# Two products' order and a sum of squares at the change of sub-layer, in a four-layer decoder step

## The diff under test

VectorE folds the squares of y in tiles 0 to 5 down to one tile instead of two, by smaller additions, and `post_stat` sums three tiles instead of four. `proj_two` waits for g_hi instead of g_lo ahead of a tile's products, takes the four products of a unit that read g_hi first (w_hi, then w_lo), for both units, then waits for g_lo and takes those that read it. In the last tile, unit 0 is finished with g_lo before unit 1 is begun.

```diff
                 if p == 3:
                     dve.wait_ge(y_squared, 5 * sub + 3)
-                    TT(sq[:, 0:2, :], sq[:, 0:2, :], sq[:, 4:6, :], ALU.add).then_inc(post_summed, 1)
+                    link(TT(sq[:, 4, :], sq[:, 4, :], sq[:, 5, :], ALU.add))
+                    TT(sq[:, 0, :], sq[:, 0, :], sq[:, 4, :], ALU.add).then_inc(post_summed, 1)
...
                 if p == 2:
                     dve.wait_ge(y_squared, 5 * sub + 2)
                     link(TT(sq[:, 0:2, :], sq[:, 0:2, :], sq[:, 2:4, :], ALU.add))
+                    link(TT(sq[:, 0, :], sq[:, 0, :], sq[:, 1, :], ALU.add))
...
+                def halves(i, k):
+
+                    for t in range(2):
+                        at = k * UC + t * P
+                        yield acc[:, 2 * ((pair + i) % 2) + t, 0:T], w_hi[:, (u + i) % SPL, at:at + P], \
+                            w_lo[:, (u + i) % SPL, at:at + P]
+
+                def with_hi(i, k):
+                    for out, wh, wl in halves(i, k):
+                        MM(out, wh, g_hi[:, k, :], start=(k == 0), stop=False)
+                    if k == 0:
+                        pe.wait_ge(lo_by_pool if on_pool[u + i] else lo_by_dve, lo_count[u + i])
+                    for out, wh, wl in halves(i, k):
+                        MM(out, wl, g_hi[:, k, :], start=False, stop=False)
+
+                def with_lo(i, k):
+                    for out, wh, wl in halves(i, k):
+                        ins = MM(out, wh, g_lo[:, k, :], start=False, stop=(k == KD - 1))
+                    if k == KD - 1:
+                        ins.then_inc(unit_done, 1)
+
                 for k in range(KD):
                     if k == 6:
                         pre_stat(sub)
+                    pe.wait_ge(g_hi_ready, gbase(sub) + k + 1)
+                    with_hi(0, k)
+                    if k < KD - 1:
+                        with_hi(1, k)
                     pe.wait_ge(g_lo_ready, gbase(sub) + k + 1)
-                    for i in range(2):
-                        for t in range(2):
-                            out, wh = acc[:, 2 * ((pair + i) % 2) + t, 0:T], w_hi[:, (u + i) % SPL, k * UC + t * P:
-                                                                                  k * UC + t * P + P]
-                            MM(out, wh, g_hi[:, k, :], start=(k == 0), stop=False)
-                            MM(out, wh, g_lo[:, k, :], start=False, stop=False)
-                    for i in range(2):
-                        if k == 0:
-                            pe.wait_ge(lo_by_pool if on_pool[u + i] else lo_by_dve, lo_count[u + i])
-                        for t in range(2):
-                            ins = MM(acc[:, 2 * ((pair + i) % 2) + t, 0:T],
-                                     w_lo[:, (u + i) % SPL, k * UC + t * P:k * UC + t * P + P], g_hi[:, k, :],
-                                     start=False, stop=(k == KD - 1))
-                        if k == KD - 1:
-                            ins.then_inc(unit_done, 1)
+                    with_lo(0, k)
+                    if k == KD - 1:
+                        with_hi(1, k)
+                    with_lo(1, k)
...
-                column_sums([(sq[:, 0, :], (post_summed, sums_at(sub))), (sq[:, 1, :], None),
+                column_sums([(sq[:, 0, :], (post_summed, sums_at(sub))),
                              (sq[:, 6, :], (y_squared, 5 * sub + 4)), (sq[:, 7, :], (y_squared, 5 * sub + 5))], stat)
```

## The computation

```python
def rms_norm(x, g):
    y = x * lax.rsqrt(jnp.mean(x * x, axis=-1, keepdims=True) + NORM_EPS)
    return y * g

for i in range(DEPTH):
    ...
    xp = xp + rms_norm(mixer(rms_norm(xp, g[0])), g[1])
    xp = xp + rms_norm(swiglu(rms_norm(xp, g[2]), w_ffn_in[i], w_ffn_out[i]), g[3])
```

## The kernel as it stood

| | us |
|---|---|
| median of 3 runs | 1870.18 (1868.98 to 1871.69) |
| span of the profiled execution | 1870.7 |
| TensorE busy (matmuls) | 1789.4 (96%) |
| VectorE busy | 1004.9 (54%) |
| ScalarE busy | 876.1 (47%) |
| GpSimd busy | 775.8 (41%) |
| TensorE's share of the chain that ended last | 82% |
| VectorE's share of it | 8% |

### Profiler output for the unedited kernel

One profiled execution on the slowest core, in us unless ns is written; L12 is line 12 of the kernel. 1 busy time (PEld: TensorE's weight loads), 2 busy tenths in 40 slices (PEclk: granted clock), 3 DMA queues, 4 the chain that ended last, 5 costly groups with the idle time before them and its releaser, 6 DMA issues.

```text
span 1870.7 us, 33101 instructions
## 1 busy us (share of the span) xinstructions
PE 1789.4 (96%) x14552; PEld 1692.6 (90%) x14552; DVE 1004.9 (54%) x1058; ACT 876.1 (47%) x1016; POOL 775.8 (41%) x227
## 2 busy tenths in 40 slices
PE   8999999999979999999999978999999999999998
PEld 7888888999969999888988867999998888889998
DVE  4444346675386753545554555776254444467743
ACT  5455445443454444444444445444454555544443
POOL 4554545545215554322112101355355544555551
PEclk9999999999989999999999989999999999999999
DMA  8677864555334556745555532355667678545552
GB/s 272 239 239 273 290 213 157 181 180 168 126 112 154 179 175 206 217 160 166 162 146 157 150 95 90 126 178 164 208 209 271 234 261 288 192 137 180 180 186 86
DMA packets 306037, 346.36 MB, mean 185 GB/s; under 512 B 7847, under 2 KB 269479, under 8 KB 305887
## 3 DMA queue, kind: packets, MB, share of 16 engines
q1 hardware_dynamic: 257968, 260.36, 44.2%
q10 hardware_dynamic: 47927, 83.90, 12.9%
HBM read 299.66 MB, written 44.82 MB: 184 GB/s over the span
## 4 chain that ended last, share of the span: by engine, by line
PE 82%; DVE 8%; ACT 3%; issue 2%; POOL 2%; DMA 1%; ACTq 1%; DVEq 0%; PEldq 0%
PE acc L1474 21%; PE acc L1475 20%; PE acc L1481 20%; PE mix L1882 2%; PE mix L1616 2%; POOL w_lo L1378 2%; PE mix L1536 1%; PE acc L1502 1%; PE acc L1503 1%; DVE w_lo L925 1%; ACT w_hi L434 1%; PE acc L1508 1%; PE mix L1635 1%; PE mix L1605 1%; DMA st<-in_state_ret_dram 1%
## 5 line engine op out<-in xcount | busy, mean ns | idle before, releaser
L1378 POOL TENSOR_TENSOR w_lo<-raw,w_hi 128x2048 fp32r<-128x2048 f32 (+2 forms) x162 | 691.9, 4278 | 688.0 <-ACT w_hi L434 688.0
L1474 PE MATMUL acc<-g_hi,w_hi 128*128 128x264 f32 x2544 | 641.2, 290 | 8.9 <-DVE gate L1162 2.9
L1475 PE MATMUL acc<-g_lo,w_hi 128*128 128x264 f32 x2544 | 629.9, 285 | 0.0
L434 ACT ACTIVATE w_hi<-raw 128x2048 fp32r<-128x2048 f32 (+3 forms) x260 | 456.0, 1756 | 179.3 <-PE acc L1481 80.1
L925 DVE TENSOR_TENSOR w_lo<-raw,w_hi 128x2048 fp32r<-128x2048 f32 (+2 forms) x98 | 380.2, 3880 | 270.1 <-ACT w_hi L434 270.1
L1474 PEld LDWEIGHTS acc<-g_hi,w_hi 128*128 128x128 f32 x2544 | 480.3, 189 | 21.4 <-issue 16.4
L1475 PEld LDWEIGHTS acc<-g_lo,w_hi 128*128 128x128 f32 x2544 | 482.9, 190 | 1.3
L1481 PE MATMUL acc<-g_hi,w_lo 128*128 128x264 f32 x2544 | 342.1, 285 | 0.0
L1481 PEld LDWEIGHTS acc<-g_hi,w_lo 128*128 128x128 f32 x2544 | 325.3, 188 | 2.4 <-issue 1.3
L1412 POOL TENSOR_TENSOR h_lo<-hid,h_hi 128x528 fp32r<-128x528 f32 x44 | 59.0, 1341 | 330.7 <-ACT h_hi L707 330.7
L1474 PE MATMUL acc<-h_hi,w_hi 128*128 128x264 f32 x664 | 164.0, 284 | 0.0
(11 more groups left out here) (253 smaller groups left out, 2294.9 us busy)
## 6 DMA issues: line engine op xcount, KB each, us to landing
raw<-in_w_ffn_in_dram SPq DMA_DIRECT2D x88, 1024.0 KB, 5.2
raw<-in_w_in_ret_dram SPq DMA_DIRECT2D x48, 1024.0 KB, 6.7
raw<-in_w_in_attn_dram SPq DMA_DIRECT2D x36, 1024.0 KB, 5.6
st<-in_state_ret_dram ACTq DMA_DIRECT2D x64, 512.0 KB, 6.4
out_dram<-st ACTq DMA_DIRECT2D x64, 512.0 KB, 7.1
raw<-in_w_ffn_out_dram SPq DMA_DIRECT2D x32, 768.0 KB, 4.6
raw<-in_w_ffn_out_dram SPq DMA_DIRECT2D x32, 640.0 KB, 5.0
raw<-in_w_out_ret_dram SPq DMA_DIRECT2D x16, 1024.0 KB, 8.4
```

The costliest lines, as they stand in the source:

```text
L434: A(w_hi[:, u % SPL, 0:size[u]], raw[:, u % RAW, 0:size[u]], ACT.Copy).then_inc(hi_split, 1)
L1378: TT(w_lo[:, u % SPL, 0:size[u]], raw[:, u % RAW, 0:size[u]], w_hi[:, u % SPL, 0:size[u]].bitcast(F32), ALU.subtract).then_inc(lo_by_pool, 1)
L1474: MM(out, wh, x_hi[:, ks[k], :], start=first and k == 0, stop=False)
L1475: MM(out, wh, x_lo[:, ks[k], :], start=False, stop=False)
```

## A guess before measuring

At sub-layer changes TensorE waits for one chain (column sums, square root, reciprocal, update of x, g split); elsewhere it is nearly always busy. Closings 2.9 us plus openings 2.6 us gave 5.5 us: 1864.7 us, between 1861.5 and 1868.3.

## On the chip

Change in run time: +0.3%.

| | before | after |
|---|---|---|
| median, us | 1870.93 | 1876.61 (1875.54 to 1877.84) |
| ratio to before | | 1.003, 95% interval 1.002 to 1.004 |
| span of the profiled execution, us | 1870.7 | 1876.0 |
| VectorE busy, us | 1004.9 | 1028.9 |
| mean granted clock of TensorE, share of full | 0.989 | 0.983 |

The account below looks back on a forecast made before the run.

Parts of the forecast that it names:

- VectorE's longer fold: At the closings: two more small additions, costing nothing, since the fold ended at 294.6 and the products began at 300.15.
- the rival that ends slower: At the closings: VectorE's added, linked additions stretch, about 1.5 us each, costing 10 us, 1875 us; chance of slower 0.04.
- The closings' gain: Seven closings: one column-sum product fewer saves about 0.45 us each, 3.1 us in all, counted as 2.9.
- The openings: Six openings: starting on g_hi and the last order gain five times 0.33 us and 0.95 us, 2.6 us.

## Review

### Why the prediction was wrong

**What was forecast, and what came.** The forecast was 1864.7 us, faster by 5.5, between 1861.5 and 1868.3. Measured were 1876.61 us, slower by 5.7 (ratio 1.003, interval 1.002 to 1.004).

**The step that failed: VectorE's longer fold was put at nothing, as "off the path".** The change adds two instructions to the fold of y's squares at each closing. Before it, the fold of the first retention step ended at 294.6 us and the column sums that read it began at 300.15, and I set these 5.5 us of slack against two small additions, 0.43 us each where nothing holds them up. At the two retention closings GpSimd runs four weight splits (w_lo) of 4.8 us end to end, and each VectorE addition with both inputs in SBUF ended only when a GpSimd instruction had ended: 4.69, 4.73 and 4.64 us. The fold ended at 303.91 instead of 294.64 us, and TensorE stood idle for 3.52 us. The slack was one such instruction long, not a dozen. The row of 4.97 us for one addition was read, and used only for the rival that ends slower, at 1.5 us for each of seven closings (1875 us). That price had no working behind it: two more additions of 4.97 us from 294.64 on end at 304.6, 4.4 us past the products' start, close to the late start of 3.7 us that came. And it had to be laid on the two closings where GpSimd is busy, 4.25 and 4.74 us, and not on seven.

**The main cause, shown by taking away and by adding.** The kernel is slower because VectorE's added fold instructions in the two retention closings last as long as GpSimd's splits beside them, so that the column sums start 3.7 us late, and then run slowly; this costs 9.0 us, more than the change gains elsewhere. With the old fold in the two retention steps and all else as changed, the kernel took 1866.92 us, 0.9977 of before. With the fold's change alone it took 1876.70 us. With nothing changed but the two retention closings' wide additions each split in two, same elements and no added wait between the two of a pair, it took 1880.96 us. That it is GpSimd that holds them up rests on the traces: every stretched addition of the fold ends 0.3 to 0.6 us after a GpSimd split's end, in a third place too (3.08 us beside a split of 2.95 us, off the path), and those that took 0.43 us began while no split ran. No run took GpSimd's splits out of these stretches. The Trainium skill, page SBUF — State Buffer, section "Who interferes with whom", says that a VectorE instruction with two SBUF inputs contends with a GpSimd instruction that reads SBUF, and calls the port pair that the two share an exclusive lock. The traces agree: 4.7 us for additions that take 0.43 us elsewhere, while the copy from PSUM took 0.71 us beside the same GpSimd work.

**A second term that the forecast lacked: the clock.** Behind the idle stretch TensorE's granted clock was at the lower of its two levels (1.2 GHz) for most of the column sums (mean 0.62 in the first closing, 0.50 in the second), which took 2.33 and 2.80 us where the undisturbed ones take 1.33 to 1.40. That is 0.93 and 1.40 us of the two losses. Nor was the clock at 9 tenths or more in all 40 slices before the change: it was at 8 tenths in the 12th and the 24th.

**The closings' gain was put too high.** One product fewer in seven closings was counted as 2.9 us, 0.45 us each. It was about 0.4 us in each of four feed-forward closings, 1.6 us. In the attention step's closing it was nothing (3.01 us before, 3.00 after), as the sums wait for the last tiles' squares there: the wait grew from 0.96 to 1.40 us. In the two retention closings the product left out did save its 0.38 us, inside the larger loss.

**The openings came as forecast in the trace.** The forecast was 2.6 us: 0.33 us in each of five openings, where the reciprocal, behind VectorE's own weight split, holds the first read of `acc`, and nearly 1.0 us in the second retention step. With the new order alone four openings gained 0.26 to 0.32 us, the second retention step's 0.96, the one behind pooling 0.43 to 0.83; 2.6 to 3.0 us.

**But they are hardly seen in the time**: the new order alone took 1870.45 us (0.9994, interval 0.9985 to 1.0004). Yet with the new order and the shorter column sums of the feed-forward and attention closings together, the two retention folds left as before, 3.8 us were gained; 0.3 us and the closings' 1.6 us don't add up to that, and the rest is not accounted for. What is seen, in one trace of each kernel, is that the attention step varies by as much. In all four traces with the new order (one of them with the old order in attention's own opening) it took 1.0 to 1.95 us longer from its third unit to its output projection than before, with a stretch at the lower clock between 1110 and 1124 us; in the two with the old order and another fold it was shorter, by 0.3 and 0.9 us, without that stretch. A stretch at the lower clock near 865 us stands in the three traces with the new order in attention's opening and in none of the others. With that opening alone put back to the old order the kernel took 1869.03 us beside 1870.05 us of the kernel before (ratio 0.9991, interval 0.9983 to 1.0). Whether the order brings the lower clock about, or only the moments at which the stages happen to fall, stays open.

### What to carry to other kernels

Slack on an engine that shares its way to SBUF is counted in the other engine's instructions: before adding small VectorE operations with both inputs in SBUF, look at what GpSimd runs in that very stretch, and multiply their number by the length of one GpSimd instruction. There, one wide instruction is cheaper than two narrow ones, and work saved on TensorE can be bought with much more waiting. A change made in a helper for all stages is priced stage by stage; here the same lines gained 0.4 us in four closings, nothing in one, and lost over 4 us in two.

### What the runs showed of the hardware

- An fp32 addition of 128 x 264 elements, both inputs in SBUF, took 0.43 us alone and 4.64 to 4.81 us beside back-to-back GpSimd subtractions of 4.8 us; one of twice the width took 0.70 and 4.96 to 4.99 us. One VectorE instruction came through for each GpSimd instruction.
- GpSimd paid a little as well: in the retention closings of all seven traces a split that began while an addition was still under way took 5.04 to 5.11 us (wide addition) or 4.72 to 4.83 us (narrow), the others 4.53 to 4.65 us. In the first of these closings four splits end to end took 19.20 us before the change and 19.07 after, so the added instructions cost GpSimd nothing in all.
- Copies from PSUM (0.43 and 0.71 us) were not held up in the same stretches.
- After 3.5 us idle, TensorE's six passes of the column sums took 2.33 and 2.80 us instead of 1.33 to 1.40, at a mean granted clock of 0.62 and 0.50.
